# Value projections in halves of 512 columns, another order of the projections, and other places for the attention steps

## The edit

The values of the first two layers come in two halves of 512 columns, each from two weight units (the upper and the lower four blocks of input features) and with one bank of its own for each token block. The quarters change their order, so that the last one is of k. Of the nineteen steps, twelve (0 to 11) stand in the slots in place of fourteen (0 to 13), and seven (12 to 18) run behind them in place of five. The fills of the output projection are spread over steps 13 to 17: thirteen in layer 0 (before: six, and seven behind the last step), twelve in layer 1 (before: ten, and two behind it).

```diff
-        PARTS = [("q", 0), ("k", 0), ("v", 0), ("k", 1), ("v", 1), ("q", 2), ("k", 2), ("v", 2), ("q", 3), ("k", 3), ("v", 3)]
+        PARTS = [("q", 0), ("k", 0), ("v", 0), ("v", 1), ("k", 1), ("q", 2), ("k", 2), ("v", 2), ("v", 3), ("q", 3), ("k", 3)]
...
+                elif part == "v":
+                    add_cols(wqkv, 2 * D + 512 * (c // 2), (c % 2,))
...
-        v_ready = Order(sem("v_ready"), QUARTERS + [(2, c) for c in range(3)])
+        v_ready = Order(sem("v_ready"), [(l, hc) for l in range(2) for hc in range(2)] + [(2, c) for c in range(3)])
...
-        STEPS = [[]] + [[s] for s in range(8)] + [[], [8], [9], [10], [11], [], [], [12], [13]]
-        TAIL = 14
-        FILLS = ({15: 4, 17: 2}, {15: 4, 16: 3, 17: 3})
+        STEPS = [[], [0], [1], [2], [3], [], [4], [5], [6], [7], [8], [9], [10], [], [11], [], [], []]
+        TAIL = 12
+        FILLS = ({13: 2, 14: 3, 15: 4, 16: 2, 17: 2}, {13: 2, 14: 3, 15: 3, 16: 2, 17: 2})
         KEPT = (3, 4)
...
         def part_bank(part, c):
-            return bank[(PARTS.index((part, c)) + 1) % 4]
+            return bank[{("k", 0): 2, ("k", 1): 1, ("q", 2): 2, ("k", 2): 3, ("q", 3): 2, ("k", 3): 3}[part, c]]
+
+        def v_bank(hc, b):
+            return bank[(3, 0)[b] if hc == 0 else b]
...
             def tail_0():
+                for b in range(TB):
+                    attention_step(0, 12 + b)
+                    turn_hi("att0", b, 0)
                 copy_turned(0, 12)
-                turn_hi("att0", 0, 0)
                 values_out(2)
                 exponentials(0, 14)
                 copy_turned(0, 13)
-                turn_hi("att0", 1, 0)
                 exponentials(0, 15)
...
-                def v_copy(c):
-                    used(act, first["v", 0, c])
-                    cols = slice(256 * c, 256 * c + 256)
+                def v_copy(hc):
+                    used(act, first["v", 0, 2 * hc + 1])
+                    cols = slice(512 * hc, 512 * hc + 512)
...
+                def values(hc, kh):
+
+                    u = first["v", l, 2 * hc + kh]
+                    w_hi, w_lo = (w.rearrange("p (k n) -> p k n", k=4) for w in unit(u))
+                    for b in range(TB):
+                        if (l, kh) != (0, 0):
+                            need(mix, b, kh)
+                        if kh == 0 and hc == 0 and b == 1:
+                            wait(pe, q_ready, l, 0)
+                        if kh == 0 and hc == 1:
+                            wait(pe, *((v_ready, l, 0) if b == 0 else (k_ready, l, 1)))
+                        for k in range(4):
+                            ins = three(v_bank(hc, b)[:, :], x_of(4 * kh + k, tok(b)), (w_hi[:, k, :], w_lo[:, k, :]),
+                                        kh == 0 and k == 0, kh == 1 and k == 3)
+                        if b == 1:
+                            ins.then_inc(s_used, 1)
+                        yield
...
             def tail_0():
+                for b in range(TB):
+                    attention_step(0, 12 + b)
+                    turn_lo("att0", b, 0)
                 shift(0, 14)
                 mix(13)
                 shift(0, 15)
-                turn_lo("att0", 0, 0)
                 mix(14)
-                turn_lo("att0", 1, 0)
                 mix(15)
                 split_to(first["wo", 0] + 4)
```

More of the change, by code:

```diff
@@ L775, in tail_1 @@
             def tail_1():
+                for b in range(TB):
+                    attention_step(1, 12 + b)
+                    turn_hi("att1", b, 0)
                 copy_turned(1, 12)
                 exponentials(1, 14)
-                turn_hi("att1", 0, 0)
                 copy_turned(1, 13)
                 exponentials(1, 15)
-                turn_hi("att1", 1, 0)
                 copy_turned(1, 14)
@@ L848, in head_norms @@
                     ins.then_inc(heads0.sem, 1)
-                def v_copy(c):
-                    used(act, first["v", 0, c])
-                    cols = slice(256 * c, 256 * c + 256)
+                def v_copy(hc):
+                    used(act, first["v", 0, 2 * hc + 1])
+                    cols = slice(512 * hc, 512 * hc + 512)
                     for b in range(TB):
-                        ins = nc.scalar.activation(v_s[:, b, cols], part_bank("v", c)[:, S * b:S * b + S], ACT.Copy,
+                        ins = nc.scalar.activation(v_s[:, b, cols], v_bank(hc, b)[:, :], ACT.Copy,
                                                    scale=rstd[:, b:b + 1])
@@ L876, in _ @@
                         q_out(c)
-                    if slot % 2 == 1 and part == "v" and l == 0:
-                        v_copy(c)
+                    if slot % 2 == 1 and part == "v" and c % 2 == 1 and l == 0:
+                        v_copy(c // 2)
                     if slot == 15 and l == 0:
@@ L1169, in apply @@
                     if i % 4 == 0 and l < 2:
-                        wait(pe, v_ready, l, i // 4)
+                        wait(pe, v_ready, l, i // 8)
                     if i == 0 and l == 2:
@@ L1323, in quarter @@
                     dst = part_bank(part, c)
[L1324 to L1327, removed]
+                    if (part, c) == ("k", 1):
+                        wait(pe, q_ready, l, 0)
+                    if (part, c) == ("q", 2):
+                        wait(pe, k_ready, l, 0)
+                    if (part, c) == ("k", 2):
+                        wait(pe, v_ready, l, 0)
+                    if (part, c) == ("q", 3):
+                        wait(pe, q_ready, l, 2)
+                    if (part, c) == ("k", 3):
+                        wait(pe, k_ready, l, 2)
                     w_hi, w_lo = (w.rearrange("p (k n) -> p k n", k=KD) for w in unit(u))
@@ L1331, in quarter @@
                         for k in range(KD):
[L1332 to L1339, removed]
+                            ins = three(dst[:, half], (w_hi[:, k, i * P:(i + 1) * P], w_lo[:, k, i * P:(i + 1) * P]),
+                                        x_of(k, x_cols), i == 0 and k == 0, k == KD - 1)
                         if i == 1:
@@ L1368, in head_turns @@
                         turn(f"att{l}", b, c)
+                def values(hc, kh):
[5 more added lines that the diff above has]
+                        if kh == 0 and hc == 0 and b == 1:
+                            wait(pe, q_ready, l, 0)
+                        if kh == 0 and hc == 1:
[6 more added lines that the diff above has]
+                        yield
                 def quarters():
                     for part, c in PARTS[2:]:
-                        yield from quarter(part, c)
+                        if part == "v":
+                            yield from values(c // 2, c % 2)
+                        else:
+                            yield from quarter(part, c)
                 for slot, _ in enumerate(quarters()):
@@ L1716, in tail_1 @@
             def tail_1():
+                for b in range(TB):
+                    attention_step(1, 12 + b)
+                    turn_lo("att1", b, 0)
                 shift(1, 14)
@@ L1719, in tail_1 @@
                 shift(1, 15)
-                turn_lo("att1", 0, 0)
-                turn_lo("att1", 1, 0)
                 split_to(first["wo", 1] + 4)
@@ L1923, in v_out @@
                 def v_out(c):
-                    if l == 0:
+                    if l == 0 or c % 2 == 0:
                         return
                     used(dve, first["v", l, c])
-                    cols = slice(256 * c, 256 * c + 256)
-                    src = part_bank("v", c)[:, :].rearrange("p (b n) -> p b n", b=TB)
+                    cols = slice(512 * (c // 2), 512 * (c // 2) + 512)
                     dve.wait_ge(s_bv, 16)
@@ L1931, in v_out @@
                         at = 2 * NORMS.index("mix1") + b
-                        ins = nc.vector.scalar_tensor_tensor(out=v_s[:, b, cols], in0=src[:, b, :], scalar=rstd[:, at:at + 1],
+                        ins = nc.vector.scalar_tensor_tensor(out=v_s[:, b, cols], in0=v_bank(c // 2, b)[:, :], scalar=rstd[:, at:at + 1],
                                                              in1=bias_v[:, cols], op0=ALU.mult, op1=ALU.add)
```

## What the kernel has to compute

```python
def diff_attention(h, w_qkv, w_o, ...):            # layer 0: 8 heads, two maps each
    q, k, v = jnp.split(h @ w_qkv, 3, axis=-1)
    s = jnp.einsum('mbhqd,mbhkd->mbhqk', qblk, k) * scale + bias
    a = jax.nn.softmax(s, axis=-1)
    a = a[0] - lam * a[1]
    o = jnp.einsum('bhqk,bhkd->bhqd', a, v)
    o = rmsnorm(o, subln) * (1.0 - lam_init)       # per head
    return o.reshape(B, S, D_MODEL) @ w_o

def neighborhood_attention(h, w_qkv, b_qkv, rpb, w_o):   # layer 1: 16 heads
    qkv = h @ w_qkv + b_qkv
    s = jnp.einsum('bhqd,bhkd->bhqk', q * scale, k) + bias
    a = jax.nn.softmax(jnp.where(key_mask, s, -jnp.inf), axis=-1)
    return jnp.einsum('bhqk,bhkd->bhqd', a, v) @ w_o
```

## Baseline

| | us |
|---|---|
| median of 3 executions | 1015.31 (1015.08 to 1017.59) |
| the profiled execution | 1015.26 |
| its span in the trace | 1013.4 |
| TensorE matmul busy | 993.4 (98%) |
| TensorE weight load busy | 865.7 (85%) |
| VectorE busy | 635.6 (63%) |
| ScalarE busy | 506.4 (50%) |
| GpSimd busy | 129.3 (13%) |

### Its profile

One profiled execution on the slowest core, in us unless ns is written; L12 is line 12 of the kernel. 1 busy time (PEld: TensorE's weight loads), 2 busy tenths in 40 slices (PEclk: granted clock), 3 DMA queues, 4 the chain that ended last, 5 costly groups with the idle time before them and its releaser, 6 DMA issues.

```text
span 1013.4 us, 14604 instructions
## 1 busy us (share of the span) xinstructions
PE 993.4 (98%) x5869; PEld 865.7 (85%) x5869; DVE 635.6 (63%) x981; ACT 506.4 (50%) x751; POOL 129.3 (13%) x207
## 2 busy tenths in 40 slices
PE   7999999999999999999999999999999999999997
PEld 6889788888888898988888888888989889999995
DVE  6867677555556875555765555568665877555554
ACT  7666745444444655554544444456564355434442
POOL 5000796800000000000000000012500000000000
PEclk9999999999999999999999999999999999999999
DMA  9944469955555564243475555545643337656521
GB/s 277 299 136 143 104 154 209 301 175 199 179 195 177 176 204 145 111 126 125 150 244 178 195 181 193 183 132 195 191 163 110 100 125 253 204 168 205 171 81 42
DMA packets 112724, 174.77 MB, mean 172 GB/s; under 512 B 5977, under 2 KB 73569, under 8 KB 112657
## 3 DMA queue, kind: packets, MB, share of 16 engines
q1 hardware_dynamic: 106224, 165.43, 51.0%
q0 software_dynamic: 6272, 8.15, 3.3%
q10 hardware_dynamic: 160, 0.27, 0.1%
HBM read 172.77 MB, written 1.05 MB: 172 GB/s over the span
## 4 chain that ended last, share of the span: by engine, by line
PE 91%; DVE 5%; ACT 2%; DMA 1%; issue 1%; SPq 0%; DVEq 0%; ACTq 0%
PE bank L1017 27%; PE bank L1019 27%; PE bank L1018 27%; PE bank L1130 2%; DVE wl L1531 1%; PE bank L1160 1%; PE bank L1032 1%; PE bank L1187 1%; DMA raw<-in_da_w_qkv_dram 1%; PE bank L1246 1%; PE bank L1193 1%; PE bank L1180 1%; PE bank L1140 1%; ACT wh L607 1%; PE bank L1163 0%
## 5 line engine op out<-in xcount | busy, mean ns | idle before, releaser
L1531 DVE TENSOR_TENSOR wl<-raw,wh 128x2048 fp32r<-128x2048 f32 x154 | 355.2, 2312 | 185.2 <-ACT wh L607 185.1
L607 ACT ACTIVATE wh<-raw 128x2048 fp32r<-128x2048 f32 x154 | 292.0, 1909 | 118.4 <-PE bank L1019 111.8
L1017 PE MATMUL bank<-wh,xh 128*128 128x512 f32 (+2 forms) x664 | 250.5, 377 | 1.6 <-DVE xl L1608 1.0
L1019 PE MATMUL bank<-wh,xl 128*128 128x512 f32 (+2 forms) x664 | 245.9, 370 | 0.0
L1018 PE MATMUL bank<-wl,xh 128*128 128x512 f32 (+2 forms) x664 | 245.8, 370 | 0.0
L1017 PE MATMUL bank<-xh,wh 128*128 128x256 f32 (+1 forms) x672 | 194.7, 290 | 1.0 <-DVE wl L1847 0.5
L1018 PE MATMUL bank<-xl,wh 128*128 128x256 f32 (+1 forms) x672 | 190.4, 283 | 0.0
L1019 PE MATMUL bank<-xh,wl 128*128 128x256 f32 (+1 forms) x672 | 190.4, 283 | 0.0
L1017 PEld LDWEIGHTS bank<-wh,xh 128*128 128x128 f32 (+1 forms) x664 | 125.2, 189 | 22.6 <-issue 2.0
L1019 PEld LDWEIGHTS bank<-wh,xl 128*128 128x128 f32 (+1 forms) x664 | 125.0, 188 | 22.2
L1018 PEld LDWEIGHTS bank<-wl,xh 128*128 128x128 f32 (+1 forms) x664 | 125.3, 189 | 20.3
(11 more groups left out here) (248 smaller groups left out, 854.4 us busy)
## 6 DMA issues: line engine op xcount, KB each, us to landing
raw<-in_w_ff_dram SPq DMA_DIRECT2D x32, 1024.0 KB, 5.2
raw<-in_ffn_w_gate_dram SPq DMA_DIRECT2D x44, 512.0 KB, 4.0
raw<-in_ffn_w_up_dram SPq DMA_DIRECT2D x44, 512.0 KB, 5.0
raw<-in_ffn_w_down_dram SPq DMA_DIRECT2D x22, 1024.0 KB, 5.0
raw<-in_na_w_qkv_dram SPq DMA_DIRECT2D x12, 1024.0 KB, 5.2
raw<-in_w_in_dram SPq DMA_DIRECT2D x12, 1024.0 KB, 5.2
raw<-in_da_w_qkv_dram SPq DMA_DIRECT2D x11, 1024.0 KB, 11.5
raw<-in_ple_w_gate_dram SPq DMA_DIRECT2D x8, 1024.0 KB, 5.0
```

The source lines that it names most:

```text
L607: nc.scalar.activation(wh[:, i % RING, :], raw[:, i % RAW, :], ACT.Copy).then_inc(s_hi, 1)
L1017: nc.tensor.matmul(dst, lh, rh, start=start, stop=False, skip_group_check=True)
L1019: return nc.tensor.matmul(dst, ll, rh, start=False, stop=stop, skip_group_check=True)
L1531: nc.vector.tensor_tensor(wl[:, i % RING, :], raw[:, i % RAW, :], wh[:, i % RING, :].bitcast(F32), ALU.subtract).then_inc(s_lo, 1)
```

## Forecast, written ahead of the run

TensorE was taken to bound both attention stretches; layer 0's +3.7 and layer 1's +1.6 less 2.3 us saved gave +3.0, perhaps half of 1.5 us more for the clock: 1018.8 us, 8 chances in 10 for 1013.5 to 1022.5.

## On the chip

New time over old: 1.0069, so slower.

The changed kernel takes 1022.32 us (median of 4 executions, 1022.04 to 1023.14) against 1015.19 us before: 7.1 us more, a ratio of 1.0069 with a 95% interval of 1.0054 to 1.0084. The profiled execution took 1023.14 us.

The account below looks back on a forecast made before the run.

Parts of the forecast that it names:

- TensorE bounds both attention stretches: Both layers' attention: TensorE idle 2.3 of 12 us and 0.2 of 17.5, so its changes reach end time nearly one for one.
- The seven fills of layer 0 that no longer cover the chain: Layer 0, behind the last attention product: copy, squares, roots and head scaling stand bare, about 4.5 us.
- The other waits of layer 0's longer tail: Layer 0 behind the slots: waits for last-slot keys and the first fills' split halves, estimated at 1.5 us.
- Layer 1: Layer 1 behind the slots: short chain, late keys with a bias; 1.8 us idle for 0.2, +1.6 us.
- The clock: TensorE's granted clock may fall after the bare wait: perhaps half of 1.5 us more.
- The 512-column products: Two layers: each pair of 256-column products made one saves 0.012 us; 192 pairs save 2.3 us.
- The way to the other side: Spread fills absorb layer 0's 2.3 us idle, last chain covered; with 2.3 us of columns 1010.8 us; faster given 0.1.

## Review

### Why the prediction was right, and short by half

The measured cause, outright: products of the output projection (the fills) that stood behind the last attention product were moved ahead of it. In layer 0 they had covered the chain of that product's copy, its squares, the roots and the scaling of the last heads. Without them TensorE waits 4.60 us in layer 0 and 1.09 us in layer 1 before the transposes of the second half of the heads, and behind the long wait it runs at 1.2 GHz (granted clock 0.50) for 5.6 us. With this one move made alone, in the kernel before, the time rose by 6.0 of the 7.1 us (1015.19 to 1021.21 us); with it undone alone, in the changed kernel, 5.4 us came back (1022.32 to 1016.91 us).

The forecast was 1018.8 us with a range of 1013.5 to 1022.5 (its terms, with half of the clock's 1.5 us, add up to +3.75 us, so 1019.1). The measured 1022.32 us lies 0.2 us inside its upper end: the width of the range holds it, not the sum. The terms, one by one:

- That TensorE bounds both attention stretches, so that its waits reach the end time: right. Waits, clock and saved slots account, within 0.1 us, for the +6.8 and +1.4 us of the two layers.
- The seven fills of layer 0 that no longer cover the chain, priced at about 4.5 us: right, 4.60 us.
- The other waits of layer 0's longer tail (the seven steps behind the slots), priced at 1.5 us: 2.3 us. The first scores behind the slots wait 0.82 us for the last keys, the transposes after them 0.79 us for ScalarE's copy of attention weights, the first fills 0.50 us for their split input, and the last attention product 0.17 us.
- Layer 1, priced at 1.8 us of idle time behind the slots: 2.25 us (1.09 before the transposes, 0.65 for the keys with their bias, 0.51 for a copy), and 0.42 us in front, where the first two value slots end before the keys are ready; that wait takes back only what these slots saved.
- The clock, priced at half of 1.5 us, a figure for which no row was named: it fell, and the term was too small. The transposes and ten products behind the wait took 5.94 us in place of 3.16. With 19 unused products run in the wait, the granted clock stayed at 1.00, those instructions took 3.23 us, and the whole kernel took 1020.65 us. The price is 1.7 us by this pair of medians and 2.8 us in the profiled execution of the changed kernel; with the values in products of 256 columns, and the same wait, it was 2.5 us in the profile, and in the kernel before with the fills moved alone 1.7 us. It differs from one execution to the next. The Trainium skill's page "TensorE: Matmul & The Clock Gate" says in its Part 1 that throttled is the default state and activity releases it; the runs agree, since activity in the wait, with the same chain behind it, kept the clock.
- The 512-column products, priced at 2.3 us saved: at most 1.4 us, an estimate from the slots, since the timing doesn't resolve it (cut back to 256 columns in the changed kernel, the values made it 0.6 us longer, 1022.93 against 1022.32 us). The spacing of 0.227 us was read in a long run of such products; in the slots of twelve it is 0.231 us, so a pair saves 0.009 us and not 0.012 (the forecast's own spacings, 2 x 0.119 - 0.227, give 0.011). A slot of twelve value products with the scores behind it took 3.60 us, and 3.70 us with each product cut into two of 256 columns. The Trainium skill's page "TensorE: Matmul & The Clock Gate", section "Back-to-back issue gap", gives an isolated product of N columns N/2.4 ns and a fixed 2.5 ns; by that a pair would save 2.5 ns, an estimate of 0.5 us for 192 pairs, less than the trace shows, and the trace decides.
- The way to the other side, in which the spread fills take up layer 0's idle 2.3 us and the last chain is covered after all: the first half of it came true in part (the wait before the last product fell from 1.25 to 0.17 us, but with the later keys the waits ahead of the chain still add up to 2.3 us), the second did not, because nothing stood behind that product any more. (Its time, 1010.8 us, should by its own terms have been 1010.7.)

So the step that failed is the size of the side terms: the clock by about 1 to 2 us, the waits inside the longer tails by 0.8 us in layer 0 and 0.5 us in layer 1, the saved columns by about 0.9 us, all to the same side. Mechanism and direction were right, with 3.6 us forecast and 7.1 measured. What the rest of the change costs by itself (other order, later keys, seven steps behind the slots, less the saved columns) is 1.65 us, read from the changed kernel with the fills back behind the last product (1016.91 against 1015.26 us). Whether some other order gives the wide products without late keys was not tried.

### What to carry to other kernels

Work that can go anywhere is worth most where a chain over slower engines ends in a wait of the busy engine: count the chain behind the last step before moving its cover forward. Here one wait of 4.6 us, with the half clock behind it, cost more than the 2.5 us of shorter waits that the same work could fill. Price a bare wait on TensorE as the wait and the clock behind it. Take the spacing of a product from runs as short as those that it will stand in.

### What the runs showed of the hardware that had not been expected

After an idle wait of 4.6 us TensorE ran at 1.2 GHz, with products of 512 columns every 0.43 us, for about 5.8 us in one execution (125.13 to about 130.9); after idle waits of 1.25 us (the kernel before) and 1.56 us (the fills put back), in stretches just as busy, the next products kept 0.23 us. The length of the wait doesn't settle it alone: behind a wait of 1.83 us near the start, at 30.8 us, the changed kernel ran with products of 512 columns every 0.43 us until about 35.2 us, and the kernel with the fills put back, whose program is the same up to there, kept 0.23 us behind a wait of 1.83 us. So profiled executions can differ by 1.4 us ahead of anything that was changed: the two reach layer 0's first scores at 38.99 and 37.59 us. And products whose result nobody reads, put into the long wait, made the kernel 1.7 us shorter.
